# Order of the second projection pass, place of the first GpSimd fills and order of the last norm transposes in a hybrid attention layer on Trainium2

## What was changed

The second pass takes the tiles in the order 8 to 15, then 0 to 7. Each gate stands 10 units behind the mq unit of its tile, where it stood 6 behind it; G1 is then at units 42, 44, ... 56 and G2 at 43, 45, ... 57. At `("A", 3)` GpSimd waits also for VectorE's four evictions of the first transposes (`hD_sb` 4) and fills only MV's and FV's columns; MK's nine fills are at unit 28. The first copy of mv and of fv waits for two fills, not eleven. In the ring, `tr` 3, 3 comes ahead of `up` 1, 1, next to `tr` 3, 2; by this the silu of the unit (1, 0) becomes a put-off one.

```diff
@@ order of the units
-    units = [(gname, i) for pair in (("mk", "mv"), ("mq", "fv"), ("fk", "fq")) for i in range(NT) for gname in pair]
+    TILES = list(range(NT))
+    units = [(gname, i) for pair, tiles in ((("mk", "mv"), TILES), (("mq", "fv"), TILES[8:] + TILES[:8]), (("fk", "fq"), TILES))
+             for i in tiles for gname in pair]
+    first_unit = {}
+    for n_, (gname_, i_) in enumerate(units):
+        first_unit.setdefault(gname_, n_)
+    mq_unit = {i_: n_ for n_, (gname_, i_) in enumerate(units) if gname_ == "mq"}
@@ places of the gates
     for i in range(8, NT):
-        n = 32 + 2 * i + 6
+        n = mq_unit[i] + 10
         BEFORE.setdefault(n, []).append(("G1", i))
         BEFORE.setdefault(n + 1, []).append(("G2", i))
@@ ring of the last stage
-    RING += [("up", 0, 0), ("up", 0, 1), ("tr", 3, 0), ("tr", 3, 1), ("up", 1, 0), ("tr", 3, 2), ("up", 1, 1), ("tr", 3, 3)]
+    RING += [("up", 0, 0), ("up", 0, 1), ("tr", 3, 0), ("tr", 3, 1), ("up", 1, 0), ("tr", 3, 2), ("tr", 3, 3), ("up", 1, 1)]
@@ GpSimd, at ("A", 3)
                     e.wait_ge(ada_ps, 4)
-                    e.memset(MK[:, :, :, 64:72], 0.0).then_inc(pads, 1)
-                    e.wait_ge(pads, 1)
-                    for n in range(8):
-                        e.memset(MK[:, 2 * n:2 * n + 2, :, 64 + n:65 + n], 1.0).then_inc(pads, 1)
+                    e.wait_ge(hD_sb, 4)
                     e.memset(MV[:, :, :, 64:65], 1.0).then_inc(pads, 1)
                     e.memset(FV[:, :, :, 64:65], 1.0).then_inc(pads, 1)
@@ GpSimd, units
+                elif n == 28:
+                    e.memset(MK[:, :, :, 64:72], 0.0).then_inc(pads, 1)
+                    e.wait_ge(pads, 3)
+                    for b_ in range(8):
+                        e.memset(MK[:, 2 * b_:2 * b_ + 2, :, 64 + b_:65 + b_], 1.0).then_inc(pads, 1)
@@ TensorE
-                if i == 0:
+                if n == first_unit[gname]:
                     e.wait_ge(wch_in[wb], WCNT[gname])
...
-                e.wait_ge(rope_sb, 16 + i + 1)
-                e.wait_ge(gain_sb, i + 1)
+                e.wait_ge(rope_sb, rope_ord[mq_unit[i]])
+                e.wait_ge(gain_sb, gain_ord[mq_unit[i]])
@@ ScalarE
-                    if i == 0:
-                        e.wait_ge(pads, 11)
+                    if n - 1 == first_unit[gname]:
+                        e.wait_ge(pads, 2)
```

## What the kernel has to compute

```
mod = silu(c) @ w_ada + b_ada                  # shift, scale, gate for both sub-layers
hn  = rms_norm(x, g_mix) * (1 + sc1) + sh1
proj = hn @ w_in                               # mq mk mv fq fk fv, 8 heads of 64 each, and f_logit
mq, mk = partial_rope(rms_norm(mq)), partial_rope(rms_norm(mk))     # first 16 of 64 dims
fq, fk = rms_norm(fq), rms_norm(fk)
# MoBA: blocks of 256 keys; gate = q . mean(k of a block); each query keeps its own block
#       and the top 3 blocks of the past, softmax over those
# FoX : causal softmax with the bias cum(log_sigmoid(f_logit)) of query minus that of key
x = x + gt1 * (concat(o_moba, o_fox) @ w_out)
hn = rms_norm(x, g_ffn) * (1 + sc2) + sh2
u  = causal depthwise conv, width 3, of (hn @ w_up), plus conv_b
x  = x + gt2 * ((silu(a) * val) @ w_down)      # a, val: the halves of u; 2816 channels each
```

## The kernel as it stood

| | us |
|---|---|
| median of 3 runs | 1079.32 |
| the three runs | 1076.16, 1079.32, 1100.35 |
| the profiled execution, its time | 1083.49 |
| its span on the slowest core (core 3) | 1082.0 |
| spans of the 8 cores | 1072.4 to 1082.0 |

### Profiler output for the unedited kernel

The page is one execution under the profiler, slowest core; times in us unless marked ns, Lnnn a source line. Parts: engine busy times, 40 slices in busy tenths (PEclk is TensorE's granted clock), DMA queues, the critical chain, the costliest instruction groups (busy, mean ns, idle before and its releaser), DMA issues.

```text
span 1082.0 us, 21826 instructions; the slowest of 8 cores (1072.4 to 1082.0 us)
## 1 busy us (share of the span) xinstructions
PE 1010.1 (93%) x7646; PEld 543.4 (50%) x7646; DVE 633.4 (59%) x969; ACT 566.7 (52%) x762; POOL 243.6 (23%) x288
## 2 busy tenths in 40 slices
PE   0599999999899999999999989999999999999998
PEld 0345555444667666666555534444444444444443
DVE  1467334677453323323155669994797649875985
ACT  3377334444899999999744535430345104411530
POOL 1124456423000000340000024430133103320330
PEclk9999999999899999999699989999999999999999
DMA  8974447402011110486500034320142203320315
GB/s 236 288 195 121 78 80 118 79 1 40 2 22 22 22 17 18 109 163 171 151 7 1 1 78 92 67 40 18 44 116 37 39 1 88 70 39 1 78 75 237
DMA packets 35081, 82.75 MB, mean 76 GB/s; under 512 B 19488, under 2 KB 19488, under 8 KB 32544
## 3 DMA queue, kind: packets, MB, share of 16 engines
q1 hardware_dynamic: 29648, 55.13, 17.0%
q0 software_dynamic: 5328, 26.23, 14.8%
HBM read 94.99 MB, written 8.39 MB: 96 GB/s over the span
## 4 chain that ended last, share of the span: by engine, by line
PE 77%; DVE 9%; issue 6%; DMA 4%; ACT 2%; SPq 1%; DVEq 0%; ACTq 0%
PE psum L589 67%; PE psum L760 7%; DVE arena L1219 5%; DMA arena<-w_ada 4%; DVE arena L961 2%; PE psum L612 2%; PE psum L638 1%; PE psum L804 1%; ACT arena L916 1%; ACT arena L884 1%; DVE arena L1038 0%; DVE arena L1166 0%; DVE arena L1210 0%; PE psum L702 0%; ACT arena L857 0%
## 5 line engine op out<-in xcount | busy, mean ns | idle before, releaser
L589 PE MATMUL psum<-arena 128*128 128x512 bf16 (+9 forms) x4638 | 903.4, 345 | 59.1 <-DVE arena L1010 38.2
L589 PEld LDWEIGHTS psum<-arena 128*128 128x128 bf16 (+3 forms) x4638 | 390.7, 99 | 462.9 <-issue 90.7
L916 ACT ACTIVATE arena<-psum 128x1024 bf16<-128x1024 f32 x272 | 252.9, 1077 | 11.2 <-PE psum L589 9.9
L1219 DVE SCALAR_TENSOR_TENSOR arena<-psum,arena 128x1023 f32<-128x1023 f32 (+1 forms) x176 | 224.6, 1279 | 32.7 <-ACT arena L953 22.6
L961 DVE TENSOR_TENSOR arena<-psum,arena 128x1024 f32<-128x1024 f32 (+7 forms) x254 | 174.1, 701 | 111.1 <-PE psum L589 94.6
L583 POOL TENSOR_TENSOR arena<-arena 128x1024 bf16<-128x1024 f32 x44 | 107.9, 2453 | 448.7 <-ACT arena L919 238.9
L953 ACT ACTIVATE arena<-psum,arena 128x1024 f32<-128x1024 f32 x88 | 105.8, 1202 | 84.7 <-PE psum L589 69.7
L760 PEld LDWEIGHTS psum<-arena 128*128 128x128 bf16 x2176 | 100.0, 99 | 52.4 <-issue 18.9
L760 PE MATMUL psum<-arena 128*128 128x65 bf16 x2176 | 113.9, 196 | 7.1 <-DVE arena L961 5.8
L952 ACT ACTIVATE arena<-psum 128x2 f32<-128x2 f32 x44 | 7.6, 172 | 184.8 <-PE psum L589 179.5
L1166 DVE RECIPROCAL arena<-psum 128x4 f32<-128x4 f32 x64 | 11.7, 183 | 150.2 <-PE psum L760 150.0
(11 more groups left out here) (89 smaller groups left out, 385.4 us busy)
## 6 DMA issues: line engine op xcount, KB each, us to landing
arena<-x SPq DMA_DIRECT2D x32, 512.0 KB, 12.7
arena<-w_up POOLq DMA_DIRECT2D x22, 512.0 KB, 5.2
arena<-w_down SPq DMA_DIRECT2D x22, 512.0 KB, 3.7
arena<-w_ada SPq DMA_DIRECT2D x4, 2048.0 KB, 31.3
arena<-w_ada POOLq DMA_DIRECT2D x8, 1024.0 KB, 10.6
out<-arena SPq DMA_DIRECT2D x15, 512.0 KB, 2.7
arena<-w_in POOLq DMA_DIRECT2D x6, 1024.0 KB, 11.3
arena<-w_out SPq DMA_DIRECT2D x8, 512.0 KB, 4.0
```

The source lines that it names most:

```text
L589: return e.matmul(out, lhsT=lhsT, rhs=rhs, start=start, stop=stop)
L916: e.activation(out=pt[n % NPT], in_=psum[:, ((n + 2) % 3) * 1024:((n + 2) % 3) * 1024 + 1024], func=AF.Exp).then_inc(p_sb, 1)
L1219: return e.scalar_tensor_tensor(out=cbuf[:, c_lo:c_hi], in0=src, scalar=cw[:, q_, ch:ch + 1], in1=cbuf[:, c_lo:c_hi], op0=ALU.mult, op1=AL ...
```

## On the chip

Change in run time: -1.2%.

The changed kernel takes 1067.26 us, the median of 6 runs (1064.37 to 1069.33), the kernel before 1080.5 (6 runs). The ratio is 0.9881, with a 95% interval from 0.986 to 0.9903: 1.2% faster, against a forecast of 1.1%. By a bound of 2% it is no change; by its own interval it is clear of one. The ratio leaves out the one run of the kernel before that took 1100.35 us, over 1.5% above its fastest, in a slower state of the chip that comes with any kernel.

What follows compares the result with a forecast made beforehand. TensorE, busy 93% of the span, was taken as the bound, leaving its 72 us idle and half-clock time to win. Terms -0.7 - 5.4 - 6.1 = -12.2 us gave a median of 1067.1, range 1060 to 1076.

Steps and rivals of the forecast that it cites:

- The sum: Whole kernel: -0.7 - 5.4 - 6.1 = -12.2 us, so the median goes from 1079.32 to 1067.1.
- the gates: Passes two and three: moving eight gates earlier brings the front's last reduce 5.4 us earlier (ends 2.8 and 6.1).
- the ring: Start of the up-projection: the swapped order saves 6.1 us of waiting and half clock (ends 3.5 and 6.1).
- GpSimd's fills: Start of pass one: without the fills VectorE's four-element copy ends earlier; -0.7 us (ends 0 and -1.5).
- what of it lasts: Start: unit 4 can't start before unit 0's multiply, behind ScalarE's queue, so some 0.8 of 1.5 us can be won.
- D: Rival, pass two: compares wait for GpSimd, costing 14 us on the path, kernel at 1081; chance 0.05.
- The half clock in pass three: Pass three: the 24 matmuls taking 7.03 us were said to be within the gates' sum, reduces being on wall clock.
- first term: Ahead of up (0, 1): TensorE's wait falls from 4.13 to 0.6 us, so it starts 3.6 us earlier.
- The second term: Behind up (0, 1)'s start: clock stays up, 16 matmuls take 3.46 + 0.09 instead of 6.08 us; 2.5 us.
- Putting the silu off: Up-projection: silu of (1, 0) is ready for GpSimd near 632.7, its product needed at 637.2; hidden.
- A: Rival, up-projection: the clock falls in spite of the short wait, 2.5 us less gain, kernel at 1069.6; chance 0.10.
- C: Rival, up-projection: the wait for VectorE comes back one unit later, new order worth 0, kernel at 1073.2; chance 0.07.

Runs made afterwards that it cites:

- e1: Kernel before with only GpSimd's part: MK's nine fills at unit 28, MV's and FV's behind VectorE's four evictions; ratio 0.9976.
- e6: Changed kernel without GpSimd's wait for VectorE's four evictions ahead of MV's and FV's fills; ratio to the kernel before 0.9881.
- e2: Kernel before with only the new tile order of pass two and the gates' new places; ratio 0.9938.
- e4: Kernel before with the new tile order of pass two, gates left at units 54 to 69; ratio 0.9994.
- e7: Kernel before with VectorE's compare, sum and penalty in the gates of tiles 13 to 15 cut to one block each; ratio 0.998.
- e9: Kernel before with each gate's compare taking its first input from the PSUM scores instead of their SBUF copy; ratio 0.9988.
- e10: Kernel before with compares reading PSUM and the gates of tiles 13 to 15 cut to one block on VectorE; ratio 0.997.
- e5: Kernel before, ring order untouched, with 16 extra matmuls of 512 columns in TensorE's 4.13 us wait ahead of up (0, 1); ratio 0.9971.
- e3: Kernel before with only the ring's swap, tr 3, 3 ahead of up 1, 1; ratio 0.9943.
- e8: Changed kernel with 8 more idle matmuls at the start, 4 behind the third modulation piece, 4 behind the second transposes; ratio to the kernel before 0.9892.

## Looking back

### Why the prediction was right, and where it was not

- **The sum** was 1067.1 and the median is 1067.26. The three terms were -0.7, -5.4 and -6.1; on core 3, whose rows they were made from, they came to -0.96, -5.67 and -5.97. That it is so close is partly chance. It started from a median of three runs, 1079.32, that six runs put at 1080.5. And core 3 is one of the cores on which much of the gain is clock: where no half clock followed the waits of pass three, the gates give 3.8 to 4.4 (against cores with as long a drop behind CU), and on five cores the ring gives 4.9 to 5.3.
- **GpSimd's fills.** Right in the cause (e1, e6) and in that MK's fills cost nothing at unit 28 (1.74 us against 1.43 worked out, inside 1.84). The step on what takes over was right for three cores and incomplete for the rest: "what of it lasts" was put down to ScalarE's queue and unit 0's multiply. Unit 4 does wait for that multiply on cores 0, 5 and 6. But with the fills gone VectorE first waits 0.66 us for the transposes, on cores 0, 2, 4 and 7 unit 1 waits 0.37 to 1.86 us for its weights, and on cores 1 and 3 neither wait is there and the matmuls run at half clock. The prediction had none of the three. The size, 0.7, was near the 0.96 of core 3 for another reason.
- **The gates.** Size and place right (e2, e4). Counted from CU, the reduces of units 64, 68 and 95 were forecast at 67.0, 75.1 and 128.8 us and stand at 67.30, 75.94 and 128.50: two small errors that cancel. The reason was half right: the prediction charged VectorE's work, but e7, e9 and e10 show 1.8 us of GpSimd's gain blocking two compares, and 1.1 of work. It cited the same rule only for D, as a danger in pass two. There it turned out small: compares of 128 elements took 0.29 and 0.57, those of 288 0.72 and 0.74 instead of 0.46, and TensorE, with 4.5 us a pair, waited for none.
- **The half clock in pass three** was said to be inside the sum of reduces, and it was left there: the 27 steps behind unit 68 were kept at 53.7 us. They took 52.56, as the half clock was gone (core 7, which had none before either, took 52.11 then). Before, three cores had 0.50 in 222 to 224 us, behind the 2.35 us wait, and none has it after the change. With the wait at 1.3 to 1.6 us (e7, e9) no core had it.
- **The ring.** Right in mechanism and in its first term: the start of `up` (0, 1) 3.6 us earlier, a wait of 0.52 against 0.6 worked out. The second term, 2.5 us of clock, was read from core 3 and is 1.3 to 1.7 on five of eight cores; e5 shows that it belongs to the idle time. Putting the silu off cost nothing that the stretch to the first `dn` shows.
- **A, C.** Both shown wrong by e3: the clock stays at 1.00 with 16 transposes side by side ahead, and the stretch from the seam tap to the first `dn` is 88.0 us before and after, so VectorE gives nothing back.

### What to carry to other kernels

When an engine is late, ask first what blocks it and only then how much work it has: cutting the compare to 8 elements (e7) left 1.21 us of an instruction that takes 0.17 alone, because GpSimd's gain ran beside it. When a wait goes, price the time after it too: behind an idle time of 4.13 us TensorE ran at half clock, and that was a third of the ring's gain on most cores. And work out the terms on all cores, not on the slowest alone. Before the change cores 1, 2 and 3 all had the half clock at the start, in pass three and in the ring, with spans of 1079.3, 1073.4 and 1082.0 us; what core 3 had beside them, and core 2 had not, is a stretch in attention that the change does not touch (TensorE, core 3, before):

```profile
522.00:540.00 18.00, 17.02 (x151) 0.53 0.50 139
```

Five cores had such a stretch of 10 us or more before, and one after; but only one had it in e1 and in e3 too, so nothing says that the change brought this.

### What was not expected of the hardware

- A compare of 8 elements took 1.21 us beside GpSimd's 128x512 multiply and 0.17 without it; the same compare with one input in PSUM took 0.17 beside it, and the one of 392 elements 0.57 instead of 1.60.
- A fill of 128x128 (GpSimd, write only) stretched VectorE's addition on 128x4 elements in fp32 from 0.17 to 0.61 us. A tensor_tensor on 128x4 took 0.16 beside a fill.
- The granted clock fell in the wait of 4.13 us or right behind it on all eight cores. Behind that of 2.35 us it fell on 3 of 8 cores before, and on 6, 4, 3 and 5 of 8 in e1, e3, e4 and e5, which keep the wait. Behind those of 0.66 to 1.55 us in pass three (e7, e9, e10) it fell on none. The same transposes stood ahead of the drop (before) and of no drop (e5).
- Keeping the clock up at the start (e8) gained nothing.
- Two drops have no idle time that would explain them. Behind CU, on all eight cores before and after, the clock goes to 0.50 for between 3 and 7 us while TensorE is busy, but for gaps under 0.4 us on some cores; the nearest wait for another engine, about 1 us, ended some 7 to 8 us earlier. How long the drop lasts differs by core, and with it CU to the last reduce (128.5 or 129.7 us). Core 3 after the change, TensorE in windows of 2 us, and what the 68 matmuls of the first window are:

```profile
140.00:142.00 2.00, 2.00 (x68) 1.00 0.00 0
142.00:144.00 2.00, 2.00 (x49) 0.83 0.03 8
144.00:146.00 2.00, 2.00 (x7) 0.50 0.00 0
146.00:148.00 2.00, 2.00 (x37) 0.82 0.00 0
```
```profile
L598 PE MATMUL psum<-arena 128*64 128x1 bf16 x68 | 2.3, 170 | 0.0
```

These are KM's matmuls, 112 of one column each, which run from 139.77 to 143.31; the clock falls at 143.3. On all sixteen cores of the two profiles it falls between 1.6 us ahead of the last of them and 0.6 us behind it. The other drop is at the start of the changed kernel: on cores 1, 2, 3 and 6 the clock falls 1.2 to 1.6 us behind the start of the end piece of the early modulation, which is 32 matmuls of one column too, and ahead of the wait of 1.17 us and more. So in both places TensorE counts as busy in the profile, with matmuls of one column, ahead of the drop. That these bring it is not shown: no run here changed them.
